# Head loop of a gated linear recurrence: weight products respaced among the levels, VectorE's sums reordered, PSUM banks reassigned

**Profiler page.** How to read it: one execution, slowest core, us unless ns; L and a number is a source line. 1 busy time by engine, 2 the same in 40 slices (tenths; PEclk the granted TensorE clock), 3 DMA queues, 4 the chain that set the end, 5 groups by cost and what they waited for, 6 DMA issues and landing times. The chain is left out here.

```text
span 1228.7 us, 15321 instructions
## 1 busy us (share of the span) xinstructions
PE 1187.6 (97%) x5891; PEld 639.9 (52%) x5891; DVE 598.5 (49%) x1140; ACT 223.9 (18%) x385; POOL 248.6 (20%) x216
## 2 busy tenths in 40 slices
PE   8999999989999998899999999999999899999987
PEld 4784464533333333344787888888545433333332
DVE  1885892573211111830578877788715823111107
ACT  0018400210000000111233223332122100000002
POOL 0003100004000002001355655565300031000012
PEclk9999999999999999999999999999999899999998
DMA  9900087299999999550220122203065899999994
GB/s 345 367 4 0 30 339 311 74 352 389 425 428 425 428 428 417 195 152 1 69 69 27 44 69 68 68 6 132 1 270 209 345 392 422 427 427 427 427 424 167
DMA packets 78551, 294.79 MB, mean 240 GB/s; under 512 B 6580, under 2 KB 46360, under 8 KB 65688
## 3 DMA queue, kind: packets, MB, share of 16 engines
q1 hardware_dynamic: 67904, 266.22, 55.1%
q0 software_dynamic: 4896, 17.83, 3.6%
q10 hardware_dynamic: 5688, 9.85, 2.1%
HBM read 271.34 MB, written 22.54 MB: 239 GB/s over the span
## 5 line engine op out<-in xcount | busy, mean ns | idle before, releaser
L821 PE MATMUL ps<-W,S 128*64 128x512 f32 (+1 forms) x1200 | 272.7, 593 | 2.4 <-DMA W<-moe_w_up 1.2
L821 PEld LDWEIGHTS ps<-W,S 128*64 128x64 f32 (+1 forms) x1200 | 81.6, 123 | 132.9 <-issue 131.1
L821 PE MATMUL ps<-S 128*32 128x512 f32 (+1 forms) x592 | 140.4, 593 | 0.0
L858 PE MATMUL ps<-W,hT 128*64 128x512 f32 (+1 forms) x512 | 116.0, 603 | 5.2 <-DMA W<-moe_w_down 2.1
L2334 POOL DMA_INDIRECT S<-token_rows,row_at x18 | 17.4, 969 | 504.5 <-PE ps L775 287.1
L1184 ACT ACTIVATE hT<-ps 128x512 f32<-128x512 f32 (+1 forms) x96 | 49.8, 535 | 351.0 <-PE ps L858 235.4
L858 PE MATMUL ps<-S,hT 128*32 128x512 f32 (+1 forms) x384 | 86.2, 598 | 1.0 <-DVE hT L2123 1.0
L1053 PE MATMUL ps<-W 128*128 128x256 f32 x352 | 84.8, 379 | 0.0
L2114 DVE TENSOR_TENSOR hT<-hT,ps 128x512 f32<-128x512 f32 x20 | 13.7, 685 | 126.8 <-ACT hT L1298 126.8
L2415 POOL TENSOR_TENSOR W<-S,sq 128x256 f32<-128x256 f32 x64 | 51.4, 802 | 98.0 <-DVE W L2263 46.8
L1053 PEld LDWEIGHTS ps<-W 128*128 128x128 f32 x352 | 64.9, 190 | 7.7
(11 more groups left out here) (344 smaller groups left out, 1752.4 us busy)
## 6 DMA issues: line engine op xcount, KB each, us to landing
W<-moe_w_gate SPq DMA_DIRECT2D x22, 2048.0 KB, 17.5
W<-moe_w_up SPq DMA_DIRECT2D x20, 2048.0 KB, 20.4
W<-moe_w_down SPq DMA_DIRECT2D x20, 2048.0 KB, 24.0
S<-moe_w_down SPq DMA_DIRECT2D x12, 2048.0 KB, 23.0
S<-moe_w_up SPq DMA_DIRECT2D x10, 2048.0 KB, 20.9
S<-moe_w_gate SPq DMA_DIRECT2D x8, 2048.0 KB, 17.8
slot_rows<-hT ACTq DMA_DIRECT2D x18, 512.0 KB, 10.7
W<-w_in_even SPq DMA_DIRECT2D x4, 2048.0 KB, 20.2
```

The lines of the kernel that those rows point to most:

```text
L821: last = pe.matmul(ps[a:a + n, bank, :], xgT[:, c, a:a + n], home(kind, p)[:, c, :], start=(c == 0), stop=(c == ND - 1))
L858: last = pe.matmul(ps[a:a + n, 2 + half, :], hidT[:, c, a:a + n], home(DOWN, p)[:, c, half * 512:(half + 1) * 512], start=(c == 0), stop=( ...
```

**Timings so far.**

| | before |
|---|---|
| median of 3 runs | 1230.69 us (1230.4 to 1234.47) |
| the profiled execution | 1230.51 us, span 1228.7 us, mean granted PE clock 0.99 |
| busy in the span: PE, DVE, ACT, POOL | 1187.6 (97%), 598.5 (49%), 223.9 (18%), 248.6 (20%) us |
| first and last start of a part (line 1053) | 595.2 and 865.2 us |
| windows 700:800, busy of PE, DVE, ACT, POOL | 99.6, 75.2, 32.8, 58.0 us of 100 |

**Task.**

```python
def _odd_mixer(h, w_in, w_out, lower_bounds, norm_w, layer):
    proj = (h @ w_in).astype(jnp.float32)            # 1024 -> 5 * 1024
    q, v, z_f, z_b, g = jnp.split(proj, 5, axis=-1)
    ...
    def forget(z):
        log_f = jnp.logaddexp(jnp.log(lb), jnp.log1p(-lb) + jax.nn.log_sigmoid(z))
        key = (1.0 - lb) * jax.nn.sigmoid(-z)
        return heads(log_f), heads(key)
    qh = heads(jax.nn.silu(q)) * HG_DK ** -0.5
    vh = heads(v)
    lf_f, k_f = forget(z_f)
    lf_b, k_b = forget(z_b)
    o_f = _gla_chunks(qh, k_f, vh, lf_f)             # S_t = diag(f_t) S_{t-1} + k_t v_t^T, o_t = S_t^T q_t
    flip = lambda t: jnp.flip(t, axis=1)
    o_b = flip(_gla_chunks(flip(qh), flip(k_b), flip(vh), flip(lf_b)))
    o = _rms_norm((o_f + o_b).reshape(B, S, HG_HEADS * HG_DV), norm_w) * jax.nn.silu(g)
    return o.astype(h.dtype) @ w_out
```

**Patch.** The list `spread` puts 2 parts instead of 8 ahead of a head's level 0 gram, 6 or 7 instead of 5 behind the grams of levels 1 to 7, and 4 and 4 instead of 4 and 7 behind `gram_off` and `gram_pairs`. On VectorE, U2 of the first pair moves from the end of `prepare` into update 2, the other sums of that pair one update later, U2 of the second pair into update 8, and U3 and C11 of the second pair behind the last update, ahead of C12 and C21. P7, P5 and P3 of the second pair get banks 7, 2 and 3, with waits to match; the score activation `stage_query` of X0 and X1 moves on ACT ahead of the copies of the far blocks.

```diff
--- before.py
+++ after.py
@@ -382,9 +382,9 @@
 
         ORDER = (("P1", "P6", "P2", "P7", "P5", "P4", "P3"), ("P1", "P6", "P2", "P7", "P5", "P3", "P4"))
         PART = {name: tuple(7 * pair + ORDER[pair].index(name) + 1 for pair in range(2)) for name in ORDER[0]}
-        BANK = {"P1": (4, 6), "P6": (5, 0), "P2": (6, 1), "P7": (0, 5), "P5": (1, 7), "P4": (4, 0), "P3": (5, 1)}
+        BANK = {"P1": (4, 6), "P6": (5, 0), "P2": (6, 1), "P7": (0, 7), "P5": (1, 2), "P4": (4, 0), "P3": (5, 3)}
         KEPT = {"P1": (1, 3), "P5": (2, 4)}
-        SUM = {"U2": (1, 6), "C11": (2, 7), "U3": (3, 8), "C12": (4, 9), "C21": (5, 10)}
+        SUM = {"U2": (1, 6), "C11": (2, 8), "U3": (3, 7), "C12": (4, 9), "C21": (5, 10)}
         STAGE = {"X0": (1, 5), "Y1": (2, 7), "X1": (3, 6), "Y0": (4, 7)}
         FORM = ({"S1": -5, "S2": -4, "S3": -1, "S4": 0, "U4": 3, "C22": 4},
                 {"S1": 1, "S2": 2, "S3": 5, "S4": 6, "U4": 9, "C22": 10})
@@ -1026,18 +1026,20 @@
                     elif name == "P7":
                         pe.wait_ge(forms_done, formed(hd, pair, "S3", first))
                         if pair == 1:
-                            pe.wait_ge(added, added_up(hd, 0, "C12"))
+                            if not first:
+                                pe.wait_ge(hout_done, hd)
+                                pe.wait_ge(hsq_done, hd)
                         elif first:
                             pe.wait_ge(hproj_used, 3)
                         else:
                             pe.wait_ge(added, added_up(hd - 1, 1, "C21"))
                     elif name == "P5":
                         if pair == 1:
-                            if not first:
-                                pe.wait_ge(hout_done, hd)
-                                pe.wait_ge(hsq_done, hd)
+                            pe.wait_ge(level_done, hd * LEVELS + 6)
                         elif first:
                             pe.wait_ge(hproj_used, 4)
+                        else:
+                            pe.wait_ge(added, added_up(hd - 1, 1, "C11"))
                     elif name == "P4":
                         if pair == 0:
                             pe.wait_ge(staged, kept_at(hd, 0, "P1"))
@@ -1045,7 +1047,10 @@
                             pe.wait_ge(added, added_up(hd, 1, "U2"))
                     else:
                         pe.wait_ge(forms_done, formed(hd, pair, "S4", first))
-                        pe.wait_ge(added, added_up(hd, pair, ("U2", "C11")[pair]))
+                        if pair == 0:
+                            pe.wait_ge(added, added_up(hd, 0, "U2"))
+                        else:
+                            pe.wait_ge(level_done, hd * LEVELS + 7)
                 left = {"P1": x[:, c], "P6": s2[:, c], "P2": x[:, 4 + c], "P7": y[:, c], "P5": s1[:, c],
                         "P4": y[:, 4 + c], "P3": s4[:, c]}[name]
                 right = {"P1": hT[:, c, 0:256], "P6": h_sums[2][:, c], "P2": hT[:, 4 + c, 0:256], "P7": h_sums[1][:, c],
@@ -1054,10 +1059,14 @@
                 if c == 3:
                     last.then_inc(hproj, 1)
 
-            def gram(hd, level):
+            def gram(hd, level, first=False):
 
                 if level == 0:
                     pe.wait_ge(prepped, hd + 1)
+                    if not first:
+                        pe.wait_ge(staged, kept_at(hd - 1, 1, "P5"))
+                if level == 1 and not first:
+                    pe.wait_ge(added, added_up(hd - 1, 1, "C12"))
                 if level == 2:
                     pe.wait_ge(diag_done, hd + 1)
                 if level >= 2:
@@ -1096,7 +1105,7 @@
 
             def head_pv(hd, first=False, last_head=False):
                 if not last_head:
-                    pe.wait_ge(staged, kept_at(hd, 1, "P5"))
+                    pe.wait_ge(added, added_up(hd, 1, "U3"))
                 pe.wait_ge(level_done, hd * LEVELS + LEVELS)
                 pe.wait_ge(off_done, hd * 2 + 2)
                 pe.wait_ge(vh_done, hd + 1)
@@ -1110,7 +1119,7 @@
 
                 if slot is not None:
                     parts = [((pair, name), c) for pair in range(2) for name in ORDER[pair] for c in range(4)]
-                    spread = [8, 2] + [5] * LEVELS + [4, 7]
+                    spread = [2, 2, 6, 6, 7, 6, 6, 7, 6, 4, 4]
                 else:
                     parts = [(k, (c,)) for k in range(2) for c in range(HG - 1)]
                     spread = [2, 1] + [1] * LEVELS + [2, 2]
@@ -1125,7 +1134,7 @@
 
                 fill()
                 for level in range(LEVELS + 1):
-                    gram(hd, level)
+                    gram(hd, level, first)
                     fill()
                 gram_off(hd)
                 fill()
@@ -1462,17 +1471,17 @@
                     stage_forget(hd, "X1")
                     stage_forget(hd, "Y0")
                     decay_factors(hd + 1)
-                    stage_query(hd, "X0")
                 act.wait_ge(off_ps, hd * 2 + 1)
                 copy(neighbours, ps[:, 4, :].rearrange("p (a b n) -> p a b n", a=2, b=2)).then_inc(off_done, 1)
                 if not last:
                     keep(hd, 1, "P5")
+                    stage_query(hd, "X0")
+                    stage_query(hd, "X1")
                 act.wait_ge(off_ps, hd * 2 + 2)
                 copy(attn[:, 0:2, 256:512], ps[:, 5, :].rearrange("p (a n) -> p a n", a=2))
                 copy(attn[:, 2:4, 0:256], ps[:, 6, :].rearrange("p (a n) -> p a n", a=2)).then_inc(off_done, 1)
                 if not last:
                     scaled_keys(hd + 1)
-                    stage_query(hd, "X1")
                     stage_query(hd, "Y0")
                 if not first:
                     act.wait_ge(sq_added, hd)
@@ -2182,9 +2191,6 @@
                     dve.wait_ge(hout_done, hd)
                 dve.wait_ge(hproj_used, 4 if first else taken(hd - 1, 1, "Y0"))
                 v.scalar_tensor_tensor(sg, stg[:, 2, :], nw, stg[:, 3, :], ALU.mult, ALU.mult)
-                if not last:
-                    add_part(hd, 0, "U2")
-
 
             def segment_products(s):
 
@@ -2235,7 +2241,7 @@
                                           ALU.add)
                 ins.then_inc(added, 1)
 
-            ADDS = {2: ((0, "C11"),), 3: ((0, "U3"),), 5: ((0, "C12"),), 6: ((0, "C21"),), 7: ((1, "U2"), (1, "C11")), 8: ((1, "U3"),)}
+            ADDS = {2: (0, "U2"), 3: (0, "C11"), 4: (0, "U3"), 6: (0, "C12"), 7: (0, "C21"), 8: (1, "U2")}
 
             def update(hd, u, first=False, last=False):
 
@@ -2265,8 +2271,8 @@
                                 view(src, at + step + 1, [[4, m], [1 - step, 2], [0, s]]), ALU.mult
                                 ).then_inc(keys_updated, 1)
                 if not last:
-                    for pair, name in ADDS.get(u, ()):
-                        add_part(hd, pair, name, first)
+                    if u in ADDS:
+                        add_part(hd, *ADDS[u], first)
                 if u < 8:
                     dve.wait_ge(gram_ps, hd * 8 + u + 1)
                 else:
@@ -2290,7 +2296,7 @@
                     if u < 8:
                         pick(hd, u)
                 if not last:
-                    for name in ("C12", "C21"):
+                    for name in ("U3", "C11", "C12", "C21"):
                         add_part(hd, 1, name)
 
             sums_of_hidden()
```

**Outcome.** The edit saved 0.62% of the run time.

| | before | after |
|---|---|---|
| median of 5 runs | 1230.69 us (1227.33 to 1234.92) | 1223.5 us (1222.04 to 1224.84) |
| the profiled execution | 1230.51 us, span 1228.7 | 1222.04 us, span 1220.2 |
| ratio of after to before | | 0.9938, 95% interval 0.9921 to 0.9955 |

The account below looks back on a forecast made before the run. The prediction took PE to bound the head loop, with most grams held by VectorE. A gain of 0.9 us per head, 6.3 us in seven, took 1230.7 to 1224.4 us, 8 times in 10 between 1221.5 and 1228.8 us.

Parts of the forecast that it names:

- What bounds: Head loop: PE bounds but starts grams only when VectorE releases them; five grams per head lose 0.10 to 0.37 us each.
- The size of the gain: Seven heads with parts: 0.9 us gained per head, 6.3 us in all, carried whole to the end.
- its 8 us: Seven heads: late gram starts lose near 8 us, partly including 2.1 us of idle time ahead of the far-block gram.
- VectorE's lead: Levels of each head: VectorE leads PE by over a microsecond from level 2 on, so grams find their operands ready.
- The level 0 gram: Head start: preparation ends about 3.8 us after the attention product starts, gram due at 4.3 us, about 0.5 us spare.
- The sums: End of VectorE's levels: sums moved behind the last update fall into time in which VectorE waited for PE.
- The way to slower: Preparation 2.4 us later through POOL's sum, C12 and staging; gram 0 stalls 1.9 us per head, 1237.7 us; slower 0.08.

**Why the prediction was right.**

The main cause: in the kernel before, VectorE released most grams too late for PE, because each level had only 5 parts of the weight products (2.2 us) beside a gram (0.9 us), while VectorE released a gram every 3.1 to 3.4 us. With 6 or 7 parts per level (2.6 or 3.0 us) PE is still busy when the release comes, from level 4 on in every head. The seven heads with parts took 269.73 us before and 262.43 us after, measured on PE from the first part to the seventh attention product. The medians differ by 7.2 us (1230.69 and 1223.5). With the old list of parts put back alone the kernel took 1238.53 us, 0.6% more than before the change. With the new list and only two other pieces, the new place of the first pair's sums on VectorE and ACT's activations of X0 and X1 ahead of the far-block copies, it took 1221.29 us (ratio 0.9928), the whole gain.

- **What bounds.** The prediction said that PE bounds the heads, but starts most grams only when VectorE lets it, and loses 0.10 to 0.37 us at each. It did. In a loop head of before four grams (levels 3, 4, 6 and 7) stood 0.23 to 0.25 us behind the end of their update, and after the change one does. The prediction counted five in one head, about 1.1 us; there were four, and with the far-block gram they lost about 1.0 us.
- **The size of the gain.** Forecast were 0.9 us per head, 6.3 us in seven, 1224.4 us; measured were 7.3 us and 1223.5 us. The term was too low in the first two heads, which gained 1.78 and 1.75 us, and a little high in the other five (0.80 to 0.84, the seventh 0.49). The two misses partly cancel, so that the sum came within 1 us is in part luck. The prediction took the 2.1 us of idle time ahead of the far-block gram to be partly within its 8 us; it came in two pieces of 1.05 us, one in each of the first two heads. There VectorE's query product of update 7 (its last instruction, which releases the gram) had taken 1.69 and 1.76 us, because a sum on POOL had started 0.13 and 0.06 us ahead of it; in the loop heads the same product started 0.02 us ahead of that sum and took 0.68 us. After the change no time is lost there: the far-block gram starts 1.7 us behind the end of its update.
- **VectorE's lead.** This step failed. The prediction had VectorE lead by over a microsecond from level 2 on. After the change the level 2 gram starts 0.47 us after its update has ended and the level 3 gram 0.24 us, still held, for 0.18 us per loop head; only from level 4 on is the lead about a microsecond (0.99 to 1.70 us). The wait of 1.49 us for P6 ahead of update 1 was gone, but the update, begun earlier, fell beside POOL's addition of the squares (a 1.49 us instruction for the head's normalisation), and its first product took 1.75 us instead of 0.68. With that addition moved elsewhere the product took 0.68 us again and a loop head 37.87 us instead of 38.06 (the last head gave the gain back). The miss hardly shows in the time: the still held gram costs 0.18 us, and the forecast 0.9 us was already 0.2 us less than the about 1.1 us counted as lost.
- **The level 0 gram.** The prediction gave the preparation 3.8 us from the start of the attention product and the gram 4.3 us, 0.5 us to spare. Measured: the preparation ended 3.89 us after it and the gram started 4.30 us after it, with no idle time. This held only because ACT activates X1 ahead of the far-block copies. With X1 alone put back behind them PE stood idle about 1 us ahead of the level 0 gram in each head but the first, and the kernel took 1231.79 us, the time before the change (ratio 1.0006). The prediction did not name this order as a part that pays, though its 3.8 us hold only with it.
- **The sums.** The prediction said that the sums moved behind the last update fall into time in which VectorE waits. They do, and they bring nothing: with them back in the levels the kernel took 1223.92 us (ratio to before 0.9939). Without that move and without the new banks it took 1221.29 us (0.9928, 0.9906 to 0.995). The move of the first pair's U2 is needed: put back alone it cost 2.56 us of PE per head, 1242.85 us. That the other three sums of the first pair come one update later was not tried alone.
- **The way to slower.** The prediction's rival was a late preparation, by way of POOL's sum and the staging. It did not happen here, though it lay near: 0.41 us separated the end of the preparation from the level 0 gram.

The profiled spans differ by 0.9 us more behind the heads, 329.1 and 328.2 us from the last attention product's end, where the change does nothing. In the profiled executions of the other kernels, which are the same there, this stretch took 328.1 to 329.9 us, so 0.9 us are within what it varies by without a change.

What stays open: VectorE's releases were late not only for want of parts. In all seven heads with parts of before, at levels 3, 4, 6 and 7, a short POOL instruction had begun 0.09 to 0.18 us ahead of VectorE's query product; the product took 0.98 to 1.07 us, and the gram was held. At level 5 POOL began 0.15 to 0.24 us behind it; the product took 0.68 us, and the gram was held in no head. VectorE and POOL of before, ahead of the free gram of level 5 and then of the held one of level 6:

```profile
730.88 0.68 DVE L2275 TENSOR_TENSOR S<-S 128x512 f32<-128x512 f32 x1
731.12 0.91 POOL L2415 TENSOR_TENSOR W<-S,sq 128x256 f32<-128x256 f32 x1 [0.91 <-DVE W L2263]
...
734.14 0.61 POOL L2415 TENSOR_TENSOR W<-S,sq 128x256 f32<-128x256 f32 x1 [0.88 <-DVE W L2263]
734.24 1.06 DVE L2275 TENSOR_TENSOR S<-S 128x512 f32<-128x512 f32 x1
```

Whether VectorE's product put ahead of POOL's instruction would have given part of the gain with 5 parts per level was not tried.

**What to carry to other kernels.**

Where a fast engine works through filling while a slower one prepares its next step, look at the distance from the end of the preparing instruction to the start of the waiting one. A distance that stays at the same few tenths (here 0.23 to 0.25 us in the loop heads) means that the fast engine is being held, even when its busy share says 97 to 100%. Spreading the filling so that each step holds more than the slower engine's cycle paid here, but it moves the deadlines around it: with less filling at the front, what was computed behind it (here one sum on VectorE and one activation on ACT) became the next bound, and each had to move too or the gain was gone. Undo the pieces one at a time: here two of the five pieces (the other banks, the sums behind the last update) did nothing, and two (the sum, the activation) were a condition of the one that gained.

**What was not expected of the hardware.**

VectorE and POOL hold each other up. In these traces an operation of VectorE on two SBUF operands that starts while POOL runs one of its own takes longer by what POOL had left, less about 0.1 us: 1.75 us instead of 0.68 beside a POOL addition that had begun 0.29 us ahead and had 1.20 us to go; 1.49 instead of 0.41 beside one that had 1.20 us to go (a kernel with the old list of parts and the rest of the change); 1.69 us in the first head of before beside one that had 1.14 us to go, where the same instruction took 0.68 us in the next update. With the POOL operation moved away the first took 0.68 us again. A start 0.02 us earlier turns it round: VectorE and POOL of before, first a head in the loop, then the first head:

```profile
741.00 0.68 DVE L2275 TENSOR_TENSOR S<-S 128x512 f32<-128x512 f32 x1
741.01 1.80 POOL L2378 TENSOR_TENSOR W<-W 128x512 f32<-128x512 f32 x1
...
622.59 1.69 DVE L2275 TENSOR_TENSOR S<-S 128x512 f32<-128x512 f32 x1
622.46 1.27 POOL L2378 TENSOR_TENSOR W<-W,S 128x512 f32<-128x512 f32 x1
```

In the loop VectorE was first and POOL took 1.80 us instead of 1.27; in the first head POOL was first and VectorE took 1.69 us instead of 0.68. By the Trainium skill, page "SBUF — State Buffer", section "SBUF: two separate sides", the two engines share a port pair that is held for a whole instruction, and a VectorE operation with two SBUF inputs waits for a GpSimd operation that reads SBUF; the traces agree, with these numbers. The sums, which read one operand from PSUM, took 0.40 to 0.43 us everywhere, also beside a POOL operation that had 0.99 us to go. So to start a VectorE operation earlier is not to end it earlier by as much: it may land beside a POOL operation that it used to miss, as update 1 did here.
